# Repacked weights and activations, a reordered start, and one LayerNorm sum product per macro tile

## What was changed

Six things are changed. (1) The host stores every weight piece as [128, 4096], so that a partition's 16 KB lie together (before: eight rows of 2 KB); two layouts, by output block (`_fm`) and by input block (`_tm`). (2) The host permutes x and y, so that a block of 128 tokens is one DMA of whole 4 KB rows (before: four DMAs on 32 partitions each). (3) The start is ordered anew: four blocks of x, the first two weight quarters, then the other x blocks and constants; the remaining weights come in quarters; the convolution weights are issued between them; the first normalized blocks are written by DVE and not ACT. (4) `sums` accumulates over m on DVE and GpSimd, and one `stat_mm` per macro tile replaces four. (5) In macro tile 0, `conv(2, ...)` and `conv(3, ...)` move into the second GLU, and the sum product and the normalization behind them; two products of `y_stage` also wait for the last `vhat`. (6) The last block of y is finished and stored in two halves.

```diff
-            src = W[wn][r0:r0 + 1024, c0:c0 + 512].rearrange("(kc p) n -> p kc n", p=128)
-            op("pool", lambda e: e.dma_start(out=ring[s][:], in_=src), [], wkeys(s), dma=f"w{s}")
+            op("pool", lambda e: e.dma_start(out=ring[s][:], in_=W[wn][c]), [], wkeys(s), dma=f"w{s}")
...
-        def load_h(mt, tb, eng="sp"):
-            op(eng, lambda e, s: e.dma_start(out=h[32 * s:32 * s + 32, tb, :], in_=rows(x, mt, tb, s)),
-               [], h_keys(tb), dma=f"x{tb}", n=4)
+        def load_h(mt, tb, after=()):
+            op("sp", lambda e: e.dma_start(out=h[:, tb, :], in_=rows(x, mt, tb)), after, h_keys(tb), dma=f"x{tb}")
...
+            def last_stat(tb):
+                for d, c in enumerate((cl, cols[tb])):
+                    op("act", lambda e, d=d, c=c: e.activation(
+                        out=junk[:, d * 512:(d + 1) * 512], in_=h[:, tb, d * 512:(d + 1) * 512], func=AF.Square, scale=1.0 / 32,
+                        accum_out=scol(c)), [("h", tb, d)], [("st", c), ("junk",)])
...
+            def last_final(tb):
+                for d in range(2):
+                    ds = slice(d * 512, (d + 1) * 512)
+                    op("dve", lambda e, d=d, ds=ds: e.scalar_tensor_tensor(
+                        out=obuf[d][:, 0:512], in0=h[:, tb, ds], scalar=scol(cl), in1=fing[:, ds], op0=ALU.mult, op1=ALU.mult),
+                       [("h", tb, d), ("st", cl), ("fing",)], [(f"obuf{d}",)])
+                    op("sp", lambda e, d=d, ds=ds: e.dma_start(out=rows(y, mt, tb)[:, ds], in_=obuf[d][:, 0:512]),
+                       [(f"obuf{d}",)], [], dma=f"o{d}")
...
             def sums(self, m):
...
-                op("pool", lambda e: e.tensor_tensor(out=p1, in0=sqb[:, 0, :], in1=sqb[:, 1, :], op=ALU.add),
-                   [("sqb", 0), ("sqb", 1)], [(pk, 1)])
-                for i in range(1, 4):
-                    first = a_conv[:, 4 * m, :] if i == 1 else p0
...
+                dst, dk = (p1, ("part", 1)) if m == 0 else (sqb[:, 0, :], ("sqb", 0))
+                op("pool", lambda e: e.tensor_tensor(out=dst, in0=sqb[:, 0, :], in1=sqb[:, 1, :], op=ALU.add),
+                   [("sqb", 0), ("sqb", 1)], [dk])
+                if m > 0:
+                    op("pool", lambda e: e.tensor_tensor(out=p1, in0=p1, in1=sqb[:, 0, :], op=ALU.add),
+                       [("part", 1), ("sqb", 0)], [("part", 1)])
+                for i in range(1 if m == 0 else 0, 4):
...
-            def stat_mm(self, m):
-                if m == 0:
-                    self.held = next_bank()
-                    held_banks.add(self.held)
-                pk, b = f"part{m % 2}", self.held
-                op("pe", lambda e: e.matmul(banks[b][:], lhsT=blk[:], rhs=part[m % 2], start=(m == 0), stop=(m == 3)),
-                   [(pk, 0), (pk, 1), ("blk",)], [("ps", b)])
+            def stat_mm(self):
+                self.held = next_bank()
+                held_banks.add(self.held)
+                b = self.held
+                op("pe", lambda e: e.matmul(banks[b][:], lhsT=blk[:], rhs=part, start=True, stop=True),
+                   [("part", 0), ("part", 1), ("blk",)], [("ps", b)])
...
-                add((0, 1, 3), self.stat_mm, 0)
-                add((1, 0, 4), self.stat_mm, 1)
-                add((1, 1, 3), self.stat_mm, 2)
-                add((2, 0, 4), self.stat_mm, 3)
+                add((2, 0, 4), self.stat_mm)
...
-            def y_stage(tb):
+            def y_stage(tb, after=()):
...
-                    y_stage(k + 2)
+                    y_stage(k + 2, [(f"vhat{v}", NTB - 1)])
...
+        quarters = [(i, m, "wa") for m in range(4) for i in (0, 1)]
+        quarters += [(i, m, "wb") for m in range(4) for i in (2, 3, 4)]
...
+        more_weights(2)
...
+        for tb in range(4, NTB):
+            load_h(0, tb, [("w", 0, 0), ("w", 1, 0)])
+        prologue_loads()
...
         for tb in range(4):
             nm.stat(tb)
+            first_xn(tb)
             if tb >= 1:
-                nm.xn(tb - 1)
                 nm.tr(tb - 1)
-                for i in range(2):
-                    issue_quarter(i, tb)
...
+            if tb < 3:
+                more_weights(2)
...
-        for i in range(2, NSLOT):
-            issue(i)
-        load_cw(0, 0)
-        load_cw(0, 1)
...
+                if tb == 5:
+                    more_weights(3)
+                    load_cw(0, 0)
+                if tb == 6:
+                    more_weights(3)
+                    load_cw(0, 1)
...
         m0.b_branch(2)
-        m0.stat_mm(0)
...
-        m0.conv(2, 0)
-        m0.conv(2, 1)
-        m0.stat_mm(1)
...
-        m1.glu({0: [rest[0], lambda: m0.conv(3, 0)], 1: rest[1:] + [lambda: m0.conv(3, 1), lambda: m0.stat_mm(2)],
-                3: [lambda: m0.stat_mm(3), m0.ln_var], 4: [m0.ln_rstd, lambda: m0.ln_norm(0)],
-                5: [lambda: m0.ln_norm(1)], 6: [lambda: m0.ln_norm(2)], 7: [lambda: m0.ln_norm(3)]})
+        m1.glu({0: [rest[0], lambda: m0.conv(2, 0)], 1: rest[1:] + [lambda: m0.conv(2, 1)],
+                2: [lambda: m0.conv(3, 0)], 3: [lambda: m0.conv(3, 1)],
+                4: [m0.stat_mm, m0.ln_var], 5: [m0.ln_rstd, lambda: m0.ln_norm(0)],
+                6: [lambda: m0.ln_norm(1)], 7: [lambda: m0.ln_norm(2)]})
```

More of the change, by code:

```diff
@@ L226, in build_program @@
     W = {
[L227 to L230, removed]
+        "ev_w_in": dram("ev_w_in", [5, 128, 4096]), "ev_w_out": dram("ev_w_out", [2, 128, 4096]),
+        "od_w_in": dram("od_w_in", [4, 128, 4096]), "od_w_out": dram("od_w_out", [2, 128, 4096]),
+        "w1_0": dram("w1_0", [8, 128, 4096]), "w1_1": dram("w1_1", [8, 128, 4096]),
+        "w2_0": dram("w2_0", [8, 128, 4096]), "w2_1": dram("w2_1", [8, 128, 4096]),
     }
@@ L241, in build_program @@
         xnT = sb("xnT", [128, 8, T], BF16)
-        ring = [sb(f"ring{i}", [128, 8, 512], BF16) for i in range(NSLOT)]
+        ring = [sb(f"ring{i}", [128, 4096], BF16) for i in range(NSLOT)]
+        ring_tm = [r[:].rearrange("p (k n) -> p k n", k=8) for r in ring]
+        ring_fm = [r[:].rearrange("p (m k n) -> p m k n", m=4, k=8) for r in ring]
         xn_tm = [sb(f"xn_tm{i}", [128, 1024], BF16) for i in range(NXN)]
@@ L277, in build_program @@
             mixTBs.append(place(f"mixTB{i}", bo, 4096, BF16).rearrange("p (m t) -> p m t", m=4))
-        part = [place(f"part{i}", 56576 + 2048 * i, 512) for i in range(2)]
+        part = place("part", 56576, 512)
         ln_s = place("ln_s", 60672, 1024)
@@ L319, in build_program @@
         pieces = []
-        IN0 = [("ev_w_in", 0, c * 512) for c in (1, 0, 3, 4, 2)]
+        IN0 = [("ev_w_in", c) for c in (1, 0, 3, 4, 2)]
         def mlp_pieces(L):
@@ L324, in mlp_pieces @@
             for fq in range(4):
-                r += [(f"w1_{L}", 0, (2 * fq + j) * 512) for j in range(2)]
-                r += [(f"w2_{L}", fq * 1024, d * 512) for d in range(2)]
+                r += [(f"w1_{L}", 2 * fq + j) for j in range(2)]
+                r += [(f"w2_{L}", 2 * fq + d) for d in range(2)]
             return r
@@ L330, in build_program @@
         for mt in range(n_mt):
-            pieces += [("ev_w_out", 0, d * 512) for d in range(2)] + mlp_pieces(0)
-            pieces += [("od_w_in", 0, c * 512) for c in (2, 3, 0, 1)] + [("od_w_out", 0, d * 512) for d in range(2)]
+            pieces += [("ev_w_out", d) for d in range(2)] + mlp_pieces(0)
+            pieces += [("od_w_in", c) for c in (2, 3, 0, 1)] + [("od_w_out", d) for d in range(2)]
             if 1 <= mt < n_mt - 1:
@@ L373, in load_cw, with rows @@
                [], [(f"cw{k}",)], dma=f"cw{k}")
-        def rows(base, mt, tb, s):
+        def rows(base, mt, tb):
             r0 = mt * T + tb * 128
-            return base[r0:r0 + 128, :].rearrange("(n s) d -> s n d", s=4)[s]
+            return base[r0:r0 + 128, :]
         def h_keys(tb):
             return [("h", tb, 0), ("h", tb, 1)]
-        def load_h(mt, tb, eng="sp"):
-            op(eng, lambda e, s: e.dma_start(out=h[32 * s:32 * s + 32, tb, :], in_=rows(x, mt, tb, s)),
-               [], h_keys(tb), dma=f"x{tb}", n=4)
+        def load_h(mt, tb, after=()):
+            op("sp", lambda e: e.dma_start(out=h[:, tb, :], in_=rows(x, mt, tb)), after, h_keys(tb), dma=f"x{tb}")
         def load_stage(mt, tb, after=()):
             v, k = (0 if mt == 1 else 1), tb % 4
-            op("sp", lambda e, s: e.dma_start(out=stages[v][k][32 * s:32 * s + 32, :], in_=rows(x, mt, tb, s)),
-               after, [(f"stage{v}{k}",)], dma=f"st{k}", n=4)
+            op("sp", lambda e: e.dma_start(out=stages[v][k], in_=rows(x, mt, tb)), after, [(f"stage{v}{k}",)], dma=f"st{k}")
         def staged(mt, tb):
@@ L506, in final_tail @@
             cols = [stcol() for _ in range(NTB)]
+            last, cl = mt + 1 == n_mt, stcol()
+            def last_stat(tb):
[3 more added lines that the diff above has]
+                        accum_out=scol(c)), [("h", tb, d)], [("st", c), ("junk",)])
```

(124 more changed lines are left out.)

15 lines of the change are left out of this document (6 added, 9 removed).

## What the kernel has to compute

```python
def reference(x, ...):            # x: (16, 2048, 1024) float32
    h = x
    # layer 0: conv mixers
    z = rms_norm(h) @ ev_w_in                       # 1024 -> 2560
    a_val, a_gate, b_gate, c_gate, b_val = split(z, 5 x 512)
    a = a_val * sigmoid(a_gate)
    a = causal_depthwise_conv(a, conv_a_w, 31) + conv_a_b
    a = silu(layer_norm(a over its 512 channels))
    bo = b_gate * causal_depthwise_conv(c_gate * b_val, conv_b_w, 3)
    h = h + concat([a, bo]) @ ev_w_out              # 1024 -> 1024
    h = h + relu(rms_norm(h) @ w1_0)**2 @ w2_0      # 1024 -> 4096 -> 1024
    # layer 1: chunked gMLP
    u, v = split(gelu(rms_norm(h) @ od_w_in + b))   # 1024 -> 2 x 1024
    v = layer_norm(v)
    sv = lower_triangular(w_s) applied per head group in chunks of 128 positions, + b_s
    h = h + (u * sv) @ od_w_out
    h = h + relu(rms_norm(h) @ w1_1)**2 @ w2_1
    return rms_norm(h)
```

## Baseline

| | |
|---|---|
| time, median of 3 runs (lowest, highest) | 2834.27 us (2700.99, 2979.26) |
| the profiled execution's own time | 2700.51 us |
| its span | 2698.8 us |
| spans of the eight cores | 2693.4 to 2698.8 us |
| granted TensorE clock of the cores | 0.997 to 0.998 |
| PE busy | 2633.8 us (98%) |
| DVE, ACT, POOL busy | 38%, 33%, 37% |
| chain that ended last | PE 92%, DMA 3%, DVE 2%, issue 2% |
| DMA packets; of them 512 B to 2 KB | 222,870; 185,344 |
| weight queue (software_dynamic) | 190,544 packets, 202.39 MB, 51.8% of 16 engines |

### Profiler output for the unedited kernel

One profiled execution on the slowest core, in us unless ns is written; L12 is line 12 of the kernel. 1 busy time (PEld: TensorE's weight loads), 2 busy tenths in 40 slices (PEclk: granted clock), 3 DMA queues, 4 the chain that ended last, 5 costly groups with the idle time before them and its releaser, 6 DMA issues.

```text
span 2698.8 us, 39680 instructions; the slowest of 8 cores (2693.4 to 2698.8 us)
## 1 busy us (share of the span) xinstructions
PE 2633.8 (98%) x13162; PEld 1263.5 (47%) x13424; DVE 1032.0 (38%) x1561; ACT 886.9 (33%) x1493; POOL 991.3 (37%) x1208
## 2 busy tenths in 40 slices
PE   5899999999999999999999999999999999999998
PEld 2544444455444444445544444444554444454443
DVE  2474223732533214743244211665224511264223
ACT  3434114432324235412233323542223421254112
POOL 3214324443444342403353444141335344325323
PEclk9999999999999999999999999999999999999999
DMA  9636644576578564456668775355666965526543
GB/s 185 129 49 104 91 63 66 71 109 106 87 156 165 97 91 63 64 96 96 98 109 184 121 119 74 53 80 95 92 103 101 203 94 78 79 32 100 89 63 79
DMA packets 222870, 265.32 MB, mean 98 GB/s; under 512 B 20432, under 2 KB 205776, under 8 KB 220624
## 3 DMA queue, kind: packets, MB, share of 16 engines
q0 software_dynamic: 190544, 202.39, 51.8%
q1 hardware_dynamic: 31744, 59.34, 8.2%
q10 hardware_dynamic: 384, 1.05, 0.1%
HBM read 439.67 MB, written 17.04 MB: 169 GB/s over the span
## 4 chain that ended last, share of the span: by engine, by line
PE 92%; DMA 3%; DVE 2%; issue 2%; SPq 1%; ACT 0%; POOL 0%; DVEq 0%; POOLq 0%; ACTq 0%
PE bank L530 87%; PE bank L773 2%; PE bank L433 2%; DMA ring<-od_w_out 1%; DVE arena L1003 1%; DMA ring<-ev_w_in 1%; SPq L697 1%; DMA arena<-convw 0%; PE bank L808 0%; DVE arena L976 0%; DMA h<-x 0%; DVE arena L951 0%; PE bank L997 0%; DMA ws_scr<-arena 0%; ACT junk L408 0%
## 5 line engine op out<-in xcount | busy, mean ns | idle before, releaser
L530 PE MATMUL bank<-xnT,ring 128*128 128x512 bf16 x5764 | 1283.9, 380 | 13.6 <-DMA ring<-ev_w_in 4.8
L530 PE MATMUL bank<-ring,arena 128*128 128x512 bf16 x4994 | 1115.8, 380 | 8.1 <-DMA ring<-od_w_out 1.5
L552 DVE TENSOR_TENSOR h<-bank,h 128x512 f32<-128x512 f32 x640 | 440.1, 691 | 1301.0 <-PE bank L530 1260.6
L530 PEld LDWEIGHTS bank<-xnT,ring 128*128 128x128 bf16 x5888 | 572.4, 98 | 687.1 <-issue 17.9
L530 PEld LDWEIGHTS bank<-ring,arena 128*128 128x128 bf16 x5120 | 497.5, 98 | 591.8 <-issue 6.3
L580 POOL TENSOR_TENSOR arena<-arena 128x512 bf16<-128x512 f32 x512 | 552.1, 1084 | 290.9 <-ACT arena L578 289.6
L578 ACT ACTIVATE arena<-bank 128x512 f32<-128x512 f32 x512 | 303.7, 596 | 976.7 <-PE bank L530 942.4
L350 POOL DMA_DIRECT2D ring<-w x128 | 117.1, 915 | 445.1 <-PE bank L530 442.2
L408 ACT ACTIVATE junk<-h 128x1024 bf16<-128x1024 f32 x136 | 143.0, 1052 | 193.6 <-DVE h L552 188.1
L436 DVE TENSOR_TENSOR xnT<-bank,sm 128x1024 bf16<-128x1024 bf16 x128 | 155.2, 1217 | 67.7 <-PE bank L433 67.7
L410 POOL TENSOR_SCALAR st<-st 128x1 f32<-128x1 f32 x160 | 36.5, 228 | 373.9 <-ACT junk L408 372.4
(11 more groups left out here) (75 smaller groups left out, 1018.1 us busy)
## 6 DMA issues: line engine op xcount, KB each, us to landing
ring<-w POOLq DMA_DIRECT2D x128, 1024.0 KB, 11.6
arena<-convw POOLq DMA_DIRECT2D x16, 1152.0 KB, 12.3
ring<-od_w_in POOLq DMA_DIRECT2D x16, 1024.0 KB, 11.0
y<-arena SPq DMA_DIRECT2D x128, 128.0 KB, 4.0
h<-x SPq DMA_DIRECT2D x120, 128.0 KB, 4.9
ring<-ev_w_in POOLq DMA_DIRECT2D x13, 1024.0 KB, 18.3
arena<-x SPq DMA_DIRECT2D x96, 128.0 KB, 7.2
ring<-ev_w_out POOLq DMA_DIRECT2D x8, 1024.0 KB, 13.3
```

The costliest lines, as they stand in the source:

```text
L530: r = e.matmul(banks[b][:], lhsT=lhs(kc), rhs=rhs(kc), start=start and n == 0, stop=stop and n == len(kcs) - 1)
L552: op("dve", lambda e: e.tensor_tensor(out=h[:, tb, d * 512:(d + 1) * 512], in0=banks[b][:], in1=h[:, tb, d * 512:(d + 1) * 512], op=ALU.ad ...
```

## A guess before measuring

TensorE was taken as the bound, PE busy 98% of the span; sum products 10.3 + start 8 + convolution weights 9 + end 1.5 = 29 us from 2700.5 gave 2672 us, range 2654 to 2694.

## On the chip

Run time went down by 0.55%.

The changed kernel takes 2686.1 us (median of four runs, 2684.84 to 2687.92). Against the kernel before, the ratio is 0.9945, with a 95% interval of 0.9921 to 0.9969, a gain of some 15 us. Some runs of these kernels, in which the cores of one die or of both had a lower granted clock, took 1.5% or more longer (two of the four of the kernel before, at 2834 and 2979 us; the other two took 2701.0), and they are left out of every time and ratio given here. The gain is half of the 29 us that were forecast.

What follows compares the result with a forecast made beforehand.

Steps and rivals of the forecast that it cites:

- Twelve float32 sum products fewer: Sixteen float32 sum products become four; each holds the chain for 0.86 us, so twelve fewer are worth 10.3 us.
- Steady streaming: Away from the start, weight packets growing from 2 KB to 16 KB should give nothing, as PE hardly waits there.
- The start: First 50 us: x and first weight quarters alone ahead, in long rows; first products 7 to 10 us earlier, counted 8 us.
- The wait for convolution weights and its low clock: Reload of the first cw tile: the 7.1 us wait and about 2 us of 0.86 clock go, 9 us.
- some 40 us of other products: Moving convolutions 2 and 3 into the second GLU puts some 40 us of other products before them, removing the wait.
- The end: Halving the last square (1.06 us) and final product (1.28 us) and issuing fewer stores gives 1.5 us.
- The rival path to a slower kernel: PE waits for sums and normalization every macro tile; later weight quarters late in first 100 us, lower clock: 2710 us.

## Review

### Why the prediction was half right

The forecast was 2672 us, 29 us less than 2700.5, in four terms; the kernel came out at 2686.1. The direction was right, the size was twice the measured one. **The main cause of what was measured**, about half of the gain, is TensorE work removed: with four float32 sum products per macro tile put back into the changed kernel, it took 7.0 us more by times (2693.1 us), 8.6 by ratios. The forecast's shortfall lies in waits that were taken to vanish and were handed on or only shortened: 7.7 us are missing at the convolution weights, 4.7 at the end and 3.7 at the start. PE below is TensorE's matmul stream. Point by point:

- *"Twelve float32 sum products fewer are worth 10.3 us."* Right for PE's work, slightly too much for the time. In the second GLU, which macro tiles 0 and 1 run together at the start, the one product now follows its adds at once and waits 1.5 us for GpSimd, so 8.8 us are left; putting them back cost 7.0 to 8.6.

- *"Steady streaming gives nothing although its packets grow."* The rows in HBM grew from 2 KB to 16 KB, the mean packet of the weight queue, as counted, from 1.1 to 6.8 KB, and PE's busy share is 98% as before. No run here put the old rows back alone, so this is not shown: the other terms leave little over for it (0.6 us in the sum below), and what the rows did for the start is not told apart.

- *"The start gives 8 us."* Too much. The first product was forecast 7 to 10 us earlier and starts at 23.7 us instead of 26.7, 3.0 us earlier. The second half of the first GLU starts at 45.0 instead of 49.3, and the 4.3 us are kept up to 81 us. PE's waits for the first weights, 4.8 us before, are gone, but those for normalized blocks of x are 18.7 us of the 21.3 before. By the trace, the x blocks themselves now bound it: the third block's transposes still wait 6.0 us and start at 18.7 us, and on the chain that ended last a block of x lands 12.9 us after its issue. No run tests this term alone.

- *"The wait for convolution weights and its low clock go, 9 us."* This is the step that failed most. The 7.1 us wait went, and PE waited 5.8 us on the slowest core (3.4 to 8.3 on the eight) at the same place, with the clock of that window at 0.86 as before: 1.3 us gained instead of 9. Moving convolution 2 away (convolution 3 had been in the second GLU already) took from ACT the evictions that lay before the square of a block of x still under way. ACT stood at that square 7.8 us, and behind it were the readings of finished gate banks for which PE waited. With only the squares of the last two blocks of x moved behind these, PE worked through the window at clock 1.00, and the time fell by 7.9 us, to 2678.2. On the slowest cores the wait had cost its 5.8 us and 2.6 us more, since the 32 products behind it took 9.69 us at the low clock and take 7.07 without it. The forecast's "some 40 us of other products" ahead of the moved convolution are about 11 us where PE does not stand (105.2 to 116.0 us on core 0); that was enough for its weights. The forecast looked only at PE's own list of waits, and not at what the in-order ACT was doing under it.

- *"The end gives 1.5 us."* It cost 3.2 us: the tail behind the last addition to h grew from 8.6 to 11.8 us. Giving the halves of the last block free output buffers took DVE's wait for a store away and changed no time (2686.1 us), although the last store then landed 1.7 us sooner after that addition than in the kernel before: the forecast's saving is there, and hidden. The tail is set by the DRAIN that closes GpSimd's program, 9.42 us instead of 1.68. Why it is longer stays open; rewriting the last GpSimd sum left it as it was (2685.6 us).

- *Not in the forecast at all:* two calls of `y_stage`, four GpSimd products, now wait for DVE's last scaling of v. This was in the diff, and is worth about 5 us: without it the kernel took 2691.4 us, the scaling 3.75 us in place of 0.80, and PE waited 7.4 us for the results of its spatial products. In the kernel before, with 3.14 us for that scaling, PE waited 5.4 us; in the changed kernel not at all. The Trainium skill names a mechanism in "SBUF — State Buffer", section "SBUF: two separate sides": GpSimd and a DVE instruction that is in a two-port mode or has two inputs in SBUF contend for one pair of ports, which the first to start holds for its whole instruction instead of sharing it. The trace agrees in kind: the 3.75 us scaling starts at 511.6 us, while GpSimd's four products run (510.3 to 514.8), and ends at 515.4, 0.6 us after the last of them. It was thus held over more than one instruction; that the ports are the reason was not tested.

- *Also not in it:* part of that gain goes back on half of the cores. The cores fall into neighbouring pairs (0 and 1, 2 and 3, and so on), of which in each run one is early and one late, 6 to 12 us apart. Where PE no longer stops at the spatial products, it comes earlier to `od_w_out`, which on the late core of each pair has not landed: 4.0 to 5.4 us there, against 2.0 us at most on any core of the kernel before, and none on the early cores. Refilling the slots ahead of the last inverse square root in GpSimd's order gave about 3.4 us (2682.7) and drew the cores together (2674.6 to 2680.7 us). The Trainium skill has a rule that bears on it, in "DMA: Bandwidth & Descriptors", section "Measured (HBM→SBUF, 128 partitions, SWDGE, issued from GpSimd)": with both cores of an HBM domain streaming, each gets roughly half of the bandwidth. The traces show the pairs and who waits, with a median of 12.1 us from issue to landing of `od_w_out` on the late core 0 and 10.6 on the early core 1. The rule by itself would slow both alike and does not say why one is late, and that HBM is what they share there was not tested.

On the slowest cores the account is then, from the traces: sum products −10.3, start −4.3, near 110 us −1.3 (7.1 to 5.8), the new wait of the sum product +1.5, spatial waits −5.4, `od_w_out` +3.9, tail +3.2: −12.7 us, of the 13.3 us between the two spans. This sum counts waits and not what the clock took behind them. The early cores, without the `od_w_out` waits and with 3.4 to 5.4 us near 110 us, gained 20 to 24 us. The range of 2654 to 2694 held the time, since it left room for new waits; the middle of it did not.

The rival path to a slower kernel (the later sum product makes PE wait in every macro tile, and the quarters of the later weights come late) was right only in kind: new waits did come behind moved work, with low clock. But the sum product waits once, 1.5 us, and PE waits for no weight quarter in the first 100 us.

### What to carry to other kernels

When a wait of the busiest engine is to be removed by moving its work, walk the in-order queues of the engines that serve it through the same stretch: whatever stands there waiting for a transfer becomes the new wait unless it is moved too. Read the gain for every core: here four cores gained over 20 us and four about 11, and the time is that of the last one. And read every ordering edge in a diff as a change of its own; the smallest one here, one extra key on two calls of a GpSimd stage, was worth about a third of the result.

### What the runs showed of the hardware beyond that

- GpSimd's DRAIN at the end of the program takes 1.68 us on all eight cores of the kernel before and 9.42 us on all eight cores of the changed kernel and of six variants, whatever the stores do. Its cause is not settled.
- A GpSimd issue of a 1 MB weight transfer takes 0.57 us with 16 KB rows and 0.92 us with 2 KB rows (the groups of L351 and, before, L350 on the two pages); the median time to landing is 10.4 and 11.6 us.
- A DVE scaling of 128x1024 takes 0.80 us, and 3.75 us when four GpSimd products of 128x512 run beside it; it ends 0.6 us after the last of them.
- Two cores of a pair that run the same program drift apart: by 6 to 12 us in the changed kernel, 1 to 5 in the kernel before, and again 1 to 5 where the four GpSimd products no longer wait for the scaling and all cores stand at the spatial products.
